# Up projections of two MLPs with the split weights as the stationary operand

### What does this kernel compute?

```python
def squared_relu_mlp(h, w_up, w_down):          # w_up 2048 x 8192, w_down 8192 x 2048
    return jnp.square(jax.nn.relu(h @ w_up)) @ w_down
...
c = squared_relu_mlp(rms_norm(h, g[2]), mlp_w_up[i], mlp_w_down[i])
h = h + rms_norm(c, g[3])
```

### What was edited?

In 30 of the 32 up blocks (all but the first of each MLP) the weights become the stationary operand: for each 128 weight columns, `w_hi` is loaded and the high and the low half of x move past it as one matmul of 512 columns, then `w_lo` is loaded and the high half moves past it alone, 256 columns. The result comes out with the weight columns on the partitions, so that it needs no transposes. High and low columns land in two halves of a bank and are added by VectorE. The token's scale now lies along the free axis: `spread_r` broadcasts it over the partitions once in each MLP. Up blocks use four banks each, by turns `(ts, accs)` and `(scores, os)`, and are written out one by one instead of in a loop. The first up block of each MLP stays as it was; its transposes are made in the block after it.

```diff
-        a_hi = sb("a_hi", [P, KB, SEQ], F32R)
-        a_lo = sb("a_lo", [P, KB, SEQ], F32R)
+        a = sb("a", [P, KB, 2, SEQ], F32R)
...
+        up_banks = [(ts, accs), (scores, os)]
...
 # TensorE
-                def up_to_b(q, j, t):
-
-                    use = q * (2 * NB) + j * 2 + (use0 + UNITS + t)
-                    transpose_s(t, use, squared, q * (2 * NB) + j * 2 + (2 * NB * QUARTERS * layer + t + 1))
...
+                def up_block(q, blk, j):
+
+                    banks = [pair[:, f, :] for pair in up_banks[j % 2] for f in range(2)]
+                    for i in range(2 * PAIRS):
+                        pe.wait_ge(lo_made, blk * (2 * PAIRS) + (i + 1))
+                        for f in range(4):
+                            if i == 0 and f == 0:
+
+                                pe.wait_ge(acc_free, blk * 2 - 2)
+                            if i == 0 and f >= 2 and j == 0:
+
+                                pe.wait_ge(acc_free, blk * 2 + (f - 3))
+                            for k in range(SLAB_KB):
+                                kb = i * SLAB_KB + k
+                                col = slice(k * COL + f * P, k * COL + (f + 1) * P)
+                                nc.tensor.matmul(banks[f], lhsT=w_hi[:, i % SLOTS, col],
+                                                 rhs=a[:, kb, :, :].rearrange("p c n -> p (c n)"),
+                                                 start=(kb == 0), stop=False)
+                                last = nc.tensor.matmul(banks[f][:, 0:SEQ], lhsT=w_lo[:, i % SLOTS, col],
+                                                        rhs=a[:, kb, 0, :], start=False, stop=(kb == KB - 1))
+                            if i == 2 * PAIRS - 1 and f == 1:
+                                last.then_inc(half_done, 1)
+                        last.then_inc(slab_used, 1)
...
 # ScalarE
-                def up_evac(blk):
-                    for t in range(TOK):
-                        up_tile(blk, t)
...
+                def copy_low(q, blk, j):
+
+                    for p in range(2):
+                        n = 2 * w_index(layer, q, j) + p + 1
+                        product_done(act, blk, p)
+
+                        at_least(act, b_ready, n - 2)
+                        nc.scalar.activation(up_tiles(p), up_banks[j % 2][p][:, :, SEQ:2 * SEQ], ACT.Copy
+                                             ).then_inc(low_copied, 1)
+
+                def square_to_b(q, j):
+                    for p in range(2):
+                        act.wait_ge(rectified, 2 * w_index(layer, q, j) + p + 1)
+                        nc.scalar.activation(b_hi[:, 4 * j + 2 * p:4 * j + 2 * p + 2, :], up_tiles(p), ACT.Square)
+                        nc.scalar.activation(up_tiles(p), up_tiles(p), ACT.Square).then_inc(b_hi_made, 1)
...
 # VectorE
+                def add_low(q, blk, j):
+
+                    r = r_all[:, :].unsqueeze(1).to_broadcast([P, 2, SEQ])
+                    for p in range(2):
+                        n = 2 * w_index(layer, q, j) + p + 1
+                        dve.wait_ge(low_copied, n)
+                        nc.vector.tensor_tensor(up_tiles(p), up_banks[j % 2][p][:, :, 0:SEQ], up_tiles(p), ALU.add
+                                                ).then_inc(acc_free, 1)
+
+                        dve.wait_ge(acc_free, 2 * blk + p + 1)
+                        nc.vector.scalar_tensor_tensor(out=up_tiles(p), in0=up_tiles(p), scalar=0.0, in1=r,
+                                                       op0=ALU.max, op1=ALU.mult).then_inc(rectified, 1)
+
+                def low_of_b(q, j):
+                    for p in range(2):
+                        dve.wait_ge(b_hi_made, 2 * w_index(layer, q, j) + p + 1)
+                        at = (slice(None), slice(4 * j + 2 * p, 4 * j + 2 * p + 2))
+                        nc.vector.tensor_tensor(b_lo[at], up_tiles(p), b_hi[at].bitcast(F32), ALU.subtract
+                                                ).then_inc(b_ready, 1)
```

More of the change, by code:

```diff
@@ L55 @@
 T_MLP0 = 2 * UNITS
-T_V = T_MLP0 + 2 * NB * QUARTERS
+T_V = T_MLP0 + TOK
+W_BLOCKS = NB * QUARTERS - 1
 T_U = T_V + UNITS
@@ L135, in trunk @@
         rot = sb("rot", [P, 4, TOK, GROUP, HALF])
+        rot_flat = rot[:, :, :, :, :].rearrange("p i t h n -> p (i t h n)")
+        r_diag = rot_flat[:, 0:SEQ].rearrange("p (t n) -> p t n", t=TOK)
+        r_all = rot_flat[:, SEQ:2 * SEQ]
+        ones = gain_rows
         sink_rows = sb("sink_rows", [P, HEADS])
@@ L147, in trunk @@
         moments = sb("moments", [P, TOK, 2])
+        a_hi, a_lo = a[:, :, 0, :], a[:, :, 1, :]
         yf = y[:, :, :].rearrange("p t n -> p (t n)")
@@ L165, in trunk @@
         wsT = work[:, D:D + SG * P].rearrange("p (g n) -> p g n", g=SG)
[L168 to L173, removed]
+        accs, ts, scores, os = (ctx.enter_context(nc.psum_tensor(name, [P, 2, COL], F32))
+                                for name in ("acc", "t", "scores", "o"))
+        acc, tb, sc, ob = ([banks[:, 0, :], banks[:, 1, :]] for banks in (accs, ts, scores, os))
+        up_banks = [(ts, accs), (scores, os)]
         junk = ob[1]
@@ L198, in trunk @@
         squared = sem("squared")
+        r_diag_made = sem("r_diag_made")
+        r_filled = sem("r_filled")
+        r_spread = sem("r_spread")
+        low_copied = sem("low_copied")
+        rectified = sem("rectified")
+        b_hi_made = sem("b_hi_made")
+        b_ready = sem("b_ready")
         y_squared = sem("y_squared")
@@ L246, in product_done, with up_tiles, w_index @@
                 eng.wait_ge(slab_used, (blk + 1) * (2 * PAIRS))
+        def up_tiles(p):
+            return s[:, p, :].rearrange("p (f n) -> p f n", f=2)
+        def w_index(layer, q, j):
+            return q * NB + (W_BLOCKS * layer + j - 1)
         def keys(c):
@@ L317, in _ @@
                 nc.gpsimd.memset(freq[:, i:i + 1], f).then_inc(consts_made, 1)
+            pool.wait_ge(small_filled, 1)
+            nc.gpsimd.memset(ones[:, :], 1.0).then_inc(consts_made, 1)
+            pool.wait_ge(consts_made, 3 + HALF)
             def load_row(n, dst, row):
@@ L346, in _, with multiply_slab @@
         def _(pe):
-            def multiply_slab(blk, x_hi, x_lo, i, t, bank=acc):
+            def multiply_slab(blk, x_hi, x_lo, i, t, bank=acc, early=False):
                 if i == 0 and not (isinstance(blk, int) and blk <= B_Q):
-                    pe.wait_ge(acc_free, blk * 2 + (t - 1))
+                    pe.wait_ge(acc_free, blk * 2 + (-2 if early else t - 1))
                 if t == 0:
@@ L368, in multiply_slab, with multiply @@
                     last.then_inc(half_done, 1)
-            def multiply(blk, x_hi, x_lo, pair, t, between=None):
-                multiply_slab(blk, x_hi, x_lo, 2 * pair, t)
+            def multiply(blk, x_hi, x_lo, pair, t, between=None, early=False):
+                multiply_slab(blk, x_hi, x_lo, 2 * pair, t, early=early)
                 if between:
@@ L519, in mlp, with first_to_b @@
             def mlp(base, layer, use0, then):
-                def up_to_b(q, j, t):
-                    use = q * (2 * NB) + j * 2 + (use0 + UNITS + t)
-                    transpose_s(t, use, squared, q * (2 * NB) + j * 2 + (2 * NB * QUARTERS * layer + t + 1))
-                def both(q, j):
-                    return {(0, 0): [lambda: up_to_b(q, j, 0)], (0, 1): [lambda: up_to_b(q, j, 1)]}
+                def first_to_b(t):
+                    transpose_s(t, use0 + UNITS + t, squared, layer * TOK + t + 1)
@@ new lines, in spread_r @@
+                def spread_r(blk):
+                    pe.wait_ge(consts_made, 3 + HALF)
+                    pe.wait_ge(r_diag_made, layer + 1)
+                    pe.wait_ge(acc_free, blk * 2)
+                    nc.tensor.matmul(acc[0][:, 0:SEQ], lhsT=ones[:, :],
+                                     rhs=rot_flat[:, 0:SEQ], start=True, stop=True
+                                     ).then_inc(r_filled, 1)
+                def up_block(q, blk, j):
[18 more added lines that the diff above has]
+                        last.then_inc(slab_used, 1)
+                        if isinstance(q, int) and q == 0 and j == 1:
+                            if i < TOK:
+                                first_to_b(i)
+                            elif i == TOK:
+                                spread_r(blk)
@@ L530, in quarter, with first_down @@
                         first_block(blk, use0)
[L531 to L535, removed]
+                    for j in range(1 if first else 0, NB):
+                        if first and j == 2:
+                            pe.wait_ge(t_lo, 4 * (use0 + UNITS + TOK))
+                            pe.wait_ge(r_spread, layer + 1)
+                        up_block(q, blk + j, j)
+                    first_down(q, blk + NB)
                     with pe.Fori(1, NB - 1 if last else NB) as j:
-                        down(q, blk + (NB + j), j, None)
+                        plain_block(blk + (NB + j), b_hi, b_lo)
                     if last:
```

(60 more changed lines are left out.)

### What did one profiled run look like?

How to read it: one execution, slowest core, us unless ns; L and a number is a source line. 1 busy time by engine, 2 the same in 40 slices (tenths; PEclk the granted TensorE clock), 3 DMA queues, 4 the chain that set the end, 5 groups by cost and what they waited for, 6 DMA issues and landing times.

```text
span 1963.8 us, 26673 instructions
## 1 busy us (share of the span) xinstructions
PE 1952.9 (99%) x8929; PEld 1606.7 (82%) x8929; DVE 1077.1 (55%) x1279; ACT 972.6 (50%) x1339; POOL 6.2 (0%) x23
## 2 busy tenths in 40 slices
PE   9999999999999999999999999999999999999998
PEld 7777888888888888888888888888888888888886
DVE  7666574544454445445767555754544544554454
ACT  7665475435434543454554444654345345434542
POOL 0000000000000000000000000000000000000000
PEclk9999999999999999999999999999999999999999
DMA  7545565565555555555475655565555565555553
GB/s 248 169 149 175 181 221 186 194 194 190 184 188 184 190 194 192 177 187 198 147 255 174 195 177 195 170 212 194 192 175 189 198 192 188 183 198 186 183 191 107
DMA packets 188653, 368.40 MB, mean 188 GB/s; under 512 B 11434, under 2 KB 11572, under 8 KB 187828
## 3 DMA queue, kind: packets, MB, share of 16 engines
q1 hardware_dynamic: 187264, 360.75, 56.2%
q0 software_dynamic: 1040, 6.82, 0.9%
q10 hardware_dynamic: 292, 0.08, 0.0%
HBM read 365.52 MB, written 2.10 MB: 187 GB/s over the span
## 4 chain that ended last, share of the span: by engine, by line
PE 99%; DMA 0%; ACT 0%; DVE 0%; issue 0%; SPq 0%; DVEq 0%; ACTq 0%
PE acc L361 31%; PE acc L363 31%; PE acc L362 31%; PE t L382 2%; PE t L395 1%; PE scores L473 0%; PE o L495 0%; PE scores L361 0%; PE scores L362 0%; PE scores L363 0%; PE t L483 0%; PE scores L607 0%; DMA h<-in_x 0%; PE t L453 0%; PE o L416 0%
## 5 line engine op out<-in xcount | busy, mean ns | idle before, releaser
L989 DVE TENSOR_TENSOR w_lo<-w_raw,w_hi 128x1024 fp32r<-128x1024 f32 x680 | 820.6, 1223 | 624.0 <-ACT w_hi L646 595.1
L646 ACT ACTIVATE w_hi<-w_raw 128x1024 fp32r<-128x1024 f32 x680 | 708.3, 1058 | 616.0 <-PE acc L363 589.2
L361 PE MATMUL acc<-w_hi,a_hi 128*128 128x512 f32 x1408 | 558.8, 397 | 0.4 <-ACT y L743 0.2
L363 PE MATMUL acc<-w_hi,a_lo 128*128 128x512 f32 x1408 | 549.4, 390 | 0.0
L362 PE MATMUL acc<-w_lo,a_hi 128*128 128x512 f32 x1408 | 548.5, 390 | 0.0
L361 PE MATMUL acc<-w_hi,b_hi 128*128 128x512 f32 x1280 | 500.9, 391 | 0.0
L363 PE MATMUL acc<-w_hi,b_lo 128*128 128x512 f32 x1280 | 498.4, 389 | 0.0
L362 PE MATMUL acc<-w_lo,b_hi 128*128 128x512 f32 x1280 | 498.1, 389 | 0.0
L361 PEld LDWEIGHTS acc<-w_hi,a_hi 128*128 128x128 f32 x1408 | 264.4, 188 | 56.4 <-issue 2.9
L363 PEld LDWEIGHTS acc<-w_hi,a_lo 128*128 128x128 f32 x1408 | 264.2, 188 | 56.6
L362 PEld LDWEIGHTS acc<-w_lo,a_hi 128*128 128x128 f32 x1408 | 264.7, 188 | 52.3
(11 more groups left out here) (132 smaller groups left out, 545.9 us busy)
## 6 DMA issues: line engine op xcount, KB each, us to landing
w_raw<-in_mlp_w_up SPq DMA_DIRECT2D x256, 512.0 KB, 4.2
w_raw<-in_mlp_w_down SPq DMA_DIRECT2D x256, 512.0 KB, 4.4
w_raw<-in_sgu_w_in SPq DMA_DIRECT2D x64, 512.0 KB, 4.6
w_raw<-in_attn_w_qkv SPq DMA_DIRECT2D x40, 512.0 KB, 4.7
w_raw<-in_attn_w_o SPq DMA_DIRECT2D x32, 512.0 KB, 4.6
w_raw<-in_sgu_w_out SPq DMA_DIRECT2D x32, 512.0 KB, 4.6
gain<-in_norm_gains POOLq DMA_DIRECT2D x4, 1024.0 KB, 6.1
h<-in_x SPq DMA_DIRECT2D x8, 256.0 KB, 6.5
```

Of the source, the lines that this page charges most:

```text
L361: nc.tensor.matmul(bank[t][:, :], lhsT=x_hi[:, kb, tok], rhs=w1, start=(kb == 0), stop=False)
L363: last = nc.tensor.matmul(bank[t][:, :], lhsT=x_lo[:, kb, tok], rhs=w1, start=False, stop=(kb == KB - 1))
L646: nc.scalar.activation(w_hi[:, i % SLOTS, :], w_raw[:, i % RAW_SLOTS, :], ACT.Copy).then_inc(hi_made, 1)
L989: nc.vector.tensor_tensor(w_lo[:, i % SLOTS, :], w_raw[:, i % RAW_SLOTS, :], w_hi[:, i % SLOTS, :].bitcast(F32), ALU.subtract).then_inc(lo ...
```

### How long did it take before?

| what | value |
|---|---|
| median of 3 runs | 1964.48 us |
| profiled execution, its time and its span | 1965.6 us, 1963.8 us |
| TensorE matmul busy | 1952.9 us (99%), 8929 instructions |
| TensorE weight load busy | 1606.7 us (82%), 8929 instructions |
| VectorE busy | 1077.1 us (55%) |
| ScalarE busy | 972.6 us (50%) |
| granted TensorE clock, mean | 0.999 |
| moved by DMA | 368.40 MB, 188 GB/s |
| chain of waits | PE 99% |

### What happened to the run time?

The edit hardly moved the run time (-0.21%).

The changed kernel takes 1960.37 us (median of 13 runs, 1959.85 to 1961.16) against 1964.34 us for the kernel before beside it (13 runs, 1963.39 to 1965.69). The ratio is 0.9979, with a 95% interval of 0.9972 to 0.9987: faster by 4.0 us, where 13.5 were forecast.

A forecast was written before the change was run, and what follows sets the result against it. TensorE was taken to bound the kernel through its instruction spacing: 1964.5 us, minus 27 for removed transposes, plus 13 for additional load-matmul pairs, gave 1951 us, range 1935 to 1968.

The forecast's parts named there:

- TensorE alone sets the end: Whole kernel: TensorE is busy for 1952.9 of 1963.8 us, so only the spacing of its instructions counts.
- the new work of VectorE and ScalarE costs nothing: Changed up blocks: added work, about 2.5 us a block on VectorE, goes into engines 55% and 50% busy, without stopping TensorE.
- The transposes, priced at 27 us: 30 up blocks: two groups of four transposes removed from each, 0.45 us a group, 27 us saved for 60 groups.
- fits behind the short matmul: Changed up blocks: the next load, about 106 ns of occupancy, fits narrowly behind a 256-column matmul's 120 ns.
- The slower kernel of 2081 us: Rival: a load takes its full 188 ns beside a running matmul, 143 us more against 27 saved; slower overall had 0.16.
- two grounds given for 106 ns: Load occupancy: records of 128- and 64-column loads differ by 53 ns; two loads in a row start 0.11 us apart.
- costs 226 + 120 ns: Changed up blocks: 64 such pairs take 22.1 us against 21.7 before, so 30 blocks give back 13 us.
- 13 ns belong to each load and matmul: Load-matmul pairs: some 13 ns above the columns belong to each; if they grew with columns, nothing given back, 1938 us.
- The steady spacing of 226 ns: Kernel before: a steady load and its 512-column matmul take 226 ns, of which the columns alone are 213.

### Why was the prediction right in its direction and wrong in its size?

The main cause of the measured outcome: what the transposes gave (29 us) is mostly eaten by the turned products themselves, which cost TensorE 23 us more than the old ones, because 128 loads and matmuls of unequal length do in a block what 96 of equal length did. Of the 23 us, 13 are the 32 extra loads and matmuls of each of the 30 turned blocks (the up blocks with the weights as the stationary operand), and 10 are a slower pace into which 24 of these blocks fall, all but those of each MLP's first quarter. The forecast had the 13 us and not the 10. With one float32 product of 0.4 us put ahead of each of the six later quarters these blocks left that pace, and the kernel took 1953.5 us in place of 1960.4. What within TensorE holds the stream in the slower pace stays open.

- The step that TensorE alone sets the end, and that the new work of VectorE and ScalarE costs nothing: right. VectorE went from 1077.1 to 1155.8 us, and TensorE stayed at 99%.
- The transposes, priced at 27 us: right, a little low. In the kernel before, a block with two groups took 22.73 us and one without 21.76, so 30 x 0.97 = 29 us. With 56 of the 60 groups put back alone the changed kernel took 26.0 us more; in its later quarters two groups cost 0.87 us.
- A load whose record is 188 ns takes only about 106 ns of TensorE's time and fits behind the short matmul: right that it fits. In the changed kernel's first quarter the loads start as follows (timeline of the weight loads):

```profile
299.88 0.19 PEld L571 LDWEIGHTS acc<-a,w_lo 128*128 128x128 f32 x1
300.11 0.19 PEld L568 LDWEIGHTS acc<-a,w_hi 128*128 128x128 f32 x1
300.23 0.19 PEld L571 LDWEIGHTS acc<-a,w_lo 128*128 128x128 f32 x1
```

  Two loads start 0.12 us apart, while each has a record of 0.19. The slower kernel of 2081 us that was held against this (a load that takes its whole record) didn't come. Of the two grounds given for 106 ns one was weak: the records of loads with 128 and 64 columns (188 and 135 ns) were taken to differ by the columns alone, but ahead of the transposes a load of 128 columns has a record of 139 ns (weight loads of the kernel before):

```profile
L382 PEld LDWEIGHTS t<-ident,s 128*128 128x128 f32 x288 | 35.7, 139 | 9.3
```

  That this ground led to about the right figure was luck. The other one, two loads in a row that start 0.11 us apart, carries the step. The Trainium skill, "TensorE: Matmul & The Clock Gate", section "LDWEIGHTS (loading the stationary operand)", puts a load at its columns / 1.2 ns, which makes 107 ns for 128 columns, an estimate. The kernel before agrees, with the 0.11 us between the starts of the two loads right behind a group of transposes.
- A pair (a matmul of 512 columns and one of 256, each with its load) costs 226 + 120 ns, taken as one figure for all 30 turned blocks, so that they give back 13 us: this is the step that failed, in its size. It holds in the first quarters (346.7 ns, 22.19 us a block) but not in the later ones (353.3 ns, 22.61 us). 24 blocks x (22.61 - 22.19) us = 10.1 us is what the sum lacked; the turned products cost 23 us more than the old ones, and not 13. That 13 ns belong to each load and matmul, and not to each column, was right: with both matmuls at 512 columns a pair took 453.3 ns, and in the faster pace at 512 and 256 it took 346.7. The 106.6 ns between them are 1/2.4 ns for each of 256 columns, and at that rate both pairs take 26.7 ns more than their columns.
- Not in the sum: the new float32 product that broadcasts the token scales (`spread_r`), with the slower pairs that stand ahead of it in its block, costs about 0.5 us in each MLP, 1 us in all.

With the measured terms: -29.1 + 12.9 + 10.1 + 1.0 = -5.1 us; the stretches of the traces say -4.8 and the medians -4.0. The steady spacing of 226 ns that the forecast was built on had been read from matmuls that are all alike, and it was carried over to a stream in which long and short ones alternate. No row of the kernel before showed such a stream, and the range should have been argued from that, not from the load alone.

The Trainium skill, "TensorE: Matmul & The Clock Gate", section "Back-to-back issue gap", says that the spacing in a stream of loads and matmuls is set by both. No run here takes the loads away, so the share of each isn't shown. The runs add that the order and what ran before matter too: the same loads and matmuls took 346.7 or 353.3 ns a pair in the same order, and 348.3 with two short matmuls side by side. The 131 ns that the Trainium skill gives there for a matmul of 512 columns isn't seen: one with its load takes 226.7 ns in the plain blocks (21.76 us / 96), and the measurement decides.

### What carries over to other kernels?

Turning a product round keeps its columns but not its number of loads and matmuls; count those, at what each costs above its columns (13.3 ns here), before the transposes that it saves are taken as gain. Where matmuls of different lengths alternate, compare the pace of the same code in different places of the trace. Two paces without any wait between them pointed here to the order on TensorE, and not to a buffer or another engine: putting two short products side by side added no instruction and gave 7 us.

### What did the runs show of the hardware?

- An alternating stream of loads and matmuls (512 and 256 columns, split type, granted clock 0.999) has at least two steady paces, 346.7 and 353.3 ns a pair, and stays in one of them over four blocks (256 pairs). After plain blocks, and after plain blocks with a group of transposes or a wide product of the split type behind them, it ran at 353.3. After one float32 product of 128x128 by 256 columns it ran at 346.7, even with one group of transposes or one wide product in between.
- A group of four transposes in the middle of the stream changes the pace at once: from 346.7 to 353.3 ns in the second turned block of an MLP, and from 353.3 to pairs of 350 and 343 ns in the third, while the same groups left 353.3 ns in every later quarter.
- Each pace is a short cycle: 346, 347, 347; or 350 and 343; or 349, 350, 361. The third adds 3 x 6.7 = 20 ns to three pairs. At 512 and 384 columns two paces were seen as well, 406.7 and 413.3 ns.
- Why a float32 product leads to the faster cycle was not found; the traces show starts, and not what the loads or the array wait for within TensorE. Which of the 384 matmuls of four plain blocks ends it is not shown.
